# Reordering weight splits and softmax pieces in two attention stages of a two-block model

**Trace summary.** How to read it: one execution, slowest core, us unless ns; L and a number is a source line. 1 busy time by engine, 2 the same in 40 slices (tenths; PEclk the granted TensorE clock), 3 DMA queues, 4 the chain that set the end, 5 groups by cost and what they waited for, 6 DMA issues and landing times.

```text
span 1330.3 us, 22147 instructions
## 1 busy us (share of the span) xinstructions
PE 1265.7 (95%) x9122; PEld 1158.9 (87%) x9122; DVE 816.1 (61%) x1206; ACT 638.9 (48%) x950; POOL 120.4 (9%) x102
## 2 busy tenths in 40 slices
PE   6999999999999999799999999999899999999997
PEld 6879888789989888699999889896799998999996
DVE  5785554445868657866556666776464566544554
ACT  6464443444565454443444555643344454444443
POOL 0240000000014021500010000215100000000000
PEclk9999999999999999899999999999999999999999
DMA  9534688775564343435443546536205453555530
GB/s 319 163 100 155 237 276 300 255 261 161 168 195 133 104 151 125 128 128 158 150 136 116 172 125 191 143 112 230 87 33 190 161 188 127 190 190 190 190 128 32
DMA packets 164570, 219.46 MB, mean 165 GB/s; under 512 B 5400, under 2 KB 135286, under 8 KB 164342
## 3 DMA queue, kind: packets, MB, share of 16 engines
q1 hardware_dynamic: 162610, 215.88, 49.9%
q10 hardware_dynamic: 1860, 2.16, 0.6%
HBM read 216.19 MB, written 1.05 MB: 163 GB/s over the span
## 4 chain that ended last, share of the span: by engine, by line
PE 79%; DVE 11%; ACT 4%; DVEq 2%; issue 2%; DMA 1%; SPq 1%; ACTq 0%
PE bank L541 22%; PE bank L543 21%; PE bank L542 21%; DVE w_lo L532 3%; PE bank L604 2%; PE bank L1348 2%; PE bank L846 2%; PE bank L834 1%; PE bank L1327 1%; ACT w_hi L523 1%; DMA arena<-arena 1%; DMA arena<-in_vec_rows 1%; PE bank L863 1%; PE bank L854 1%; DVE arena L1146 1%
## 5 line engine op out<-in xcount | busy, mean ns | idle before, releaser
L532 DVE TENSOR_TENSOR w_lo<-w_raw,w_hi 128x1024 fp32r<-128x1024 f32 (+1 forms) x350 | 427.5, 1262 | 165.9 <-ACT w_hi L523 159.1
L541 PE MATMUL bank<-act_hi,w_hi 128*128 128x256 f32 x1744 | 503.5, 289 | 24.5 <-DVE w_lo L532 10.4
L542 PE MATMUL bank<-act_lo,w_hi 128*128 128x256 f32 x1744 | 497.5, 285 | 0.0
L543 PE MATMUL bank<-act_hi,w_lo 128*128 128x256 f32 x1744 | 497.3, 285 | 0.0
L523 ACT ACTIVATE w_hi<-w_raw 128x1024 fp32r<-128x1024 f32 (+1 forms) x350 | 348.3, 1040 | 88.5 <-PE bank L543 80.6
L541 PEld LDWEIGHTS bank<-act_hi,w_hi 128*128 128x128 f32 x1744 | 338.4, 194 | 39.1 <-issue 29.9
L542 PEld LDWEIGHTS bank<-act_lo,w_hi 128*128 128x128 f32 x1744 | 338.8, 194 | 0.8 <-issue 0.2
L543 PEld LDWEIGHTS bank<-act_hi,w_lo 128*128 128x128 f32 x1744 | 338.7, 194 | 0.0
L541 PE MATMUL bank<-w_hi,side_hi 128*128 128x512 f32 (+1 forms) x392 | 150.7, 384 | 3.0 <-DVE w_lo L532 3.0
L543 PE MATMUL bank<-w_hi,side_lo 128*128 128x512 f32 (+1 forms) x392 | 147.8, 377 | 0.0
L542 PE MATMUL bank<-w_lo,side_hi 128*128 128x512 f32 (+1 forms) x392 | 147.6, 377 | 0.0
(11 more groups left out here) (325 smaller groups left out, 1449.2 us busy)
## 6 DMA issues: line engine op xcount, KB each, us to landing
w_raw<-in_w_in SPq DMA_DIRECT2D x40, 1024.0 KB, 5.7
w_raw<-in_w_up SPq DMA_DIRECT2D x32, 1024.0 KB, 5.5
w_raw<-in_w_down SPq DMA_DIRECT2D x32, 1024.0 KB, 5.0
w_raw<-in_w_mod SPq DMA_DIRECT2D x24, 1024.0 KB, 5.3
w_raw<-in_w_ffn_in SPq DMA_DIRECT2D x22, 1024.0 KB, 5.1
w_raw<-in_w_gate SPq DMA_DIRECT2D x20, 1024.0 KB, 5.2
w_raw<-in_w_ffn_out SPq DMA_DIRECT2D x11, 1024.0 KB, 5.0
w_raw<-in_w_out SPq DMA_DIRECT2D x8, 1024.0 KB, 5.2
```

Source lines behind the costliest of these rows:

```text
L532: nc.vector.tensor_tensor(wlo[:, slot, 0:n], raw[:, st.slot(name), n * half:n * (half + 1)], whi[:, slot, 0:n].bitcast(F32), ALU.subtract) ...
L541: nc.tensor.matmul(o, ahi, bhi, start=start, stop=False, skip_group_check=True)
L542: nc.tensor.matmul(o, ahi, blo, start=False, stop=False, skip_group_check=True)
L543: return nc.tensor.matmul(o, alo, bhi, start=False, stop=stop, skip_group_check=True)
```

**Old kernel.**

- time, median of 3 runs (lowest to highest): 1331.35 us (1330.5 to 1332.08)
- the profiled execution: its own time, and its span: 1332.08 us, 1330.3 us
- TensorE busy: 1265.7 us (95%)
- VectorE busy: 816.1 us (61%)
- ScalarE busy: 638.9 us (48%)
- chain that ended last: TensorE, VectorE, ScalarE: 79%, 11%, 4%
- rounding of half a chunk on ScalarE (L523), mean: 1040 ns
- subtraction of half a chunk on VectorE (L532), mean: 1262 ns
- TensorE at L541 waiting for L532, whole span: 19.0 us, 13 times

**Task.**

```python
for i in range(DEPTH):                      # DEPTH = 2
    hn = rmsnorm(h, norm1[i])
    z = hn @ w_in[i]                        # pool input u, then q, k, v of 12 heads of 64
    u = z[..., :POOL_WIDTH]
    q, k, v = jnp.split(z[..., POOL_WIDTH:], 3, axis=-1)
    ...                                     # partial rotary on q and k
    pool_out = pool_mixer(u, pool_w[i], pool_scale[i])
    attn_out = dilated_mixer(q, k, v)       # 3 groups of 4 heads, each with its own window
    h = h + jnp.concatenate([pool_out, attn_out], axis=-1) @ w_out[i]
    ...                                     # feed-forward and a gated side input
# dilated_mixer, per group: softmax(q k^T / 8, masked) v and its log-sum-exp;
# the groups are then weighted by the softmax of their log-sum-exps.
```

**Modification.** In layer 0 the third set of scores goes ahead of v1 instead of behind it, and VectorE subtracts chunk 8 behind the second set of maxima and chunk 9 behind the third, each of them formerly ahead. On ScalarE both layers take one order: the second exponentials and the copy of v0 come before chunk 9 is rounded, then the third exponentials, the copy of v1, chunk 10 and the copy of v2. In layer 1 the orders of TensorE and VectorE stay.

```diff
@@ TensorE
                 scores(0 if layer == CTX_LAYER else 1)
                 b = C("v0")
                 project_tokens(pe, (layer, 7), b)
-                if layer == CTX_LAYER:
-                    scores(1)
+                scores(1 if layer == CTX_LAYER else 2)
                 b = C("v1")
                 project_tokens(pe, (layer, 8), b)
-                scores(2)
+                if layer == CTX_LAYER:
+                    scores(2)
                 b = C("v2")
                 project_tokens(pe, (layer, 9), b)
@@ ScalarE
                 split_hi(act, chunk(layer, 7))
                 exps(0, 4)
                 split_hi(act, chunk(layer, 8))
+                exps(4, 8)
+                values(0)
                 split_hi(act, chunk(layer, 9))
-                values(0)
-                exps(4, 8)
-                if layer != CTX_LAYER:
-                    values(1)
-                    split_hi(act, chunk(layer, 10))
                 exps(8, 12)
-                if layer == CTX_LAYER:
-                    values(1)
-                    split_hi(act, chunk(layer, 10))
+                values(1)
+                split_hi(act, chunk(layer, 10))
                 values(2)
@@ VectorE
                 rotated(5)
                 windows()
-                split_lo(dve, chunk(layer, 8))
+                if layer == CTX_LAYER:
+                    split_lo(dve, chunk(layer, 8))
                 maxima(4, 8)
-                split_lo(dve, chunk(layer, 9))
+                if layer != CTX_LAYER:
+                    split_lo(dve, chunk(layer, 8))
+                split_9 = lambda: split_lo(dve, chunk(layer, 9))
+                if layer == CTX_LAYER:
+                    split_9()
                 maxima(8, 12)
+                if layer != CTX_LAYER:
+                    split_9()
                 weights(0)
                 weights(1)
                 split_lo(dve, chunk(layer, 10))
```

**Effect.** Change in run time: +0.59%.

| | time, median | ratio to the kernel before (95% interval) |
|---|---|---|
| before | 1330.97 us | |
| changed | 1338.50 us (1338.27 to 1340.71) | 1.0059 (1.0042 to 1.0077) |

The change costs 7.5 us.

What follows compares the result with a forecast made beforehand. In both attention stages TensorE was taken as bound by VectorE's low halves, and VectorE by ScalarE's high halves. Terms 3.3 + 1.5 + 1.2 = +6.0 us gave 1337.3 us, range 1333.8 to 1340.0.

Steps and rivals of the forecast that it cites:

- Layer 1, the later start of v2: Layer 1, TensorE: chunk 9, rounded after the second exponentials and v0's copy, starts v2 3.3 us later, adding 3.3 us.
- VectorE would stand in line for that chunk: Layer 1: VectorE, in its old order, waits for chunk 9's rounding; part of the 3.3 us, no separate size.
- Layer 0, +1.5 us for the waits: Layer 0, TensorE: the 2.7 us wait for weights goes, about 4 us ahead of v2 comes; copies start quicker; net +1.5 us.
- VectorE's sum constant: Layer 0: VectorE's total work is unchanged, so chunk 9's subtraction ends near 86.5, instead of the maxima at 86.99.
- The low clock, +1.2 us: Behind both new waits: a clock drop costs up to 1.7 us each, less what the old one gives back; +1.2 us.
- The way in which it could have been faster: Layer 0's 2.7 us wait and slow stretch vanish, later context projections absorb layer 1's delay: near 1327.5 us; faster given 0.04.

**Why the prediction was right, and where it was off.**

The prediction said slower, 1337.3 us, a loss of 6.0 us; measured were 1338.5 us, a loss of 7.5 us. The main cause: the reordering lets TensorE stand idle for about 4 us ahead of v2 in both layers, and v2 behind such a stretch mostly runs at 1.2 GHz (behind five of the six such waits that the traces show left idle). Putting layer 1's rounding of chunk 9 back and filling layer 0's wait with useless products took the kernel to 1331.07 us, 1.0004 (0.9995 to 1.0013) of the time before.

- **Layer 1, the later start of v2: right.** The prediction reckoned from ScalarE's new order that the rounding of chunk 9 falls behind the second exponentials and v0's copy, and that v2 starts 3.3 us later. TensorE's wait there went from 0.67 to 4.00 us, 3.33 us more. (The terms that the prediction lists add up to 434.24 and not to the 434.4 it wrote; the trace has a gap of 0.17 us ahead of the rounding, which makes up the difference.) It also said that VectorE would stand in line for that chunk; it stood 3.87 us, the last 2.6 us of them with its next scores ready. The Trainium skill, "TensorE: Matmul & The Clock Gate", section "Architectural detail: the array is 16× 32×32, not 1× 128×128", says that ScalarE and VectorE are strict FIFO, that is, take their instructions in program order only; this trace agrees, since VectorE spent those 2.6 us ahead of ready work. TensorE had nothing behind v2 that gives the time back: this move alone, on the kernel before, took it to 1336.01 us (1.0044, 1.0032 to 1.0056).
- **Layer 0, +1.5 us for the waits: the right place, but too small.** The prediction held VectorE's sum constant, so that the subtraction of chunk 9 ends where the maxima ended. It ended at 84.87 us in an execution that ran 1.69 us ahead (second scores at 63.72 against 65.41 us), thus at 86.6 us on the old clock against 86.5 us foretold. The wait ahead of v2 was 3.63 us. But v2 began at 85.6 us on the old clock where the prediction's own figures put it at 84.7 to 85 us, and it took the old start of the transposes as 89.3 us where the trace has 89.09 us. So the transposes moved by 2.3 us instead of 1.2 us. That the whole stage grew by only 1.28 us in the profiled execution is no confirmation of the 1.5 us: 1.0 us came back behind the transposes, where the clock was 1.00 and not 0.66, and the prediction had counted that under the clock. The 1.31 us wait ahead of v1 was not foreseen; VectorE, which now subtracts chunk 8 behind the second maxima, released it. Putting only chunk 9's subtraction back ahead of the third maxima took the kernel to 1340.1 us: the wait moves to the transposes.
- **The low clock, +1.2 us: too small, and near the profile by luck.** The prediction priced it from the one drop in the old profile, at up to 1.7 us each, less what the old one gives back. In layer 1, v2 took 8.09 us instead of 5.91, so 2.2 us, and it was slow (8.03 to 8.34 us) in all three profiles where the 4.0 us wait was left idle. Less the 1.0 us of the old slow stretch this is 1.1 us, near the forecast, but only because layer 0 had no drop in that execution. In layer 0 the drop struck some executions and not others: 5.83 us for v2 in the changed kernel's profile, 8.16 us when layer 1's rounding was put back and 8.43 us when products stood in layer 1's wait alone, behind waits of 3.63, 3.64 and 3.64 us; that is 2.3 and 2.6 us more. With seven useless products in each wait, v2 took 5.85 and 5.95 us and the kernel 1334.48 us (1.0030, 1.0018 to 1.0041), about half of the loss.
- **The way in which it could have been faster did not occur.** That VectorE would reach the weights early enough to delete layer 0's old wait was half true, since the 2.75 us wait ahead of the transposes went; but more than that came back ahead of v1 and v2. Nothing in the context projections absorbed layer 1's delay: they began at 441.18 us against 438.05 us in an execution whose scores ahead of v2 had ended 2.39 us earlier (428.08 against 430.47 us), so 5.5 us later.

Ahead of the experiments I held that layer 1 carries nearly all of the loss. That fell: with its rounding put back the kernel still took 1335.16 us. The changed kernel's own profile had hidden layer 0's part: that execution, at 1336.95 us the quickest, met no low clock there.

One thing stays open. Layer 1's part alone (+0.44%) and what is left without it (+0.38%) add to more than the whole (+0.59%). The intervals are wide enough to hold this. By the traces the two layers together lose 5.5 + 1.3 = 6.8 us in an execution without the drop in layer 0 and 5.5 + 3.1 = 8.6 us in one with it, and the measured 7.5 us lies between; how often the drop struck in the timed executions no run shows.

**What to carry to other kernels.**

When several in-order engines feed one, moving a producer's step later on one of them can delay every engine behind it in the chain, even those with other work ready: follow the one piece (here a chunk's rounding, its subtraction, its product) across all engines before counting a wait as removed. An idle stretch of TensorE may have to be priced twice: here as the wait (3.3 us in layer 1) and as the slower products behind it (2.2 us). And one profile shows whether the second price was paid in that execution only; compare the same products' length in several profiles.

**What the runs showed of the hardware.**

The drop of TensorE's clock was not tied to the program alone. Behind layer 0's wait ahead of v2, with the same program up to there, it came in two of three executions: v2 took 8.16 and 8.43 us behind waits of 3.64 us each and 5.83 us behind one of 3.63 us. It is the same far from the change, about 339 us into the span, where TensorE waits 1.40 us in every trace. In the kernel before, the clock was low behind that wait, and the products up to the next matmul of line L1388 took 346.40 - 339.77 = 6.63 us (the last line is the window from 335 to 345 us, with 0.83 of the clock):

```profile
339.77 0.43 PE L541 MATMUL bank<-act_hi,w_hi 128*128 128x256 f32 x1 [1.40 <-DVE act_lo L2170]
...
346.40 0.59 PE L1388 MATMUL bank<-arena,consts_sb 128*128 128x256 f32 x2
...
335.00:345.00 10.00, 8.20 (x55) 7.78 (x54) 9.35 (x16) 5.80 (x8) 0.00 (x0) 0.83 0.49 150
```

In the changed kernel the same products took 344.54 - 339.37 = 5.17 us:

```profile
339.37 0.39 PE L541 MATMUL bank<-act_hi,w_hi 128*128 128x256 f32 x1 [1.40 <-DVE act_lo L2166]
...
344.54 0.60 PE L1388 MATMUL bank<-arena,consts_sb 128*128 128x256 f32 x2
...
335.00:345.00 10.00, 8.20 (x65) 7.52 (x63) 9.34 (x16) 5.41 (x7) 0.00 (x0) 1.00 0.44 141
```

So this one stretch is worth 1.5 us between two executions; it was slow in three of the eight traces of this case, so the drop came behind a wait of 1.40 us, too. The executions of the changed kernel lie between 1336.95 and 1340.71 us. The Trainium skill, "TensorE: Matmul & The Clock Gate", section "What's actually happening", says that activity releases the throttle, and that the number of slow matmuls at a kernel's start differs from run to run. This case agrees with the first as far as it goes: in all four places where useless products filled the wait, v2 ran at 2.4 GHz (5.85 to 6.02 us). The difference from run to run shown here, 8.16 against 5.83 us, stands in the middle of the kernel.

A float32 product of 128x128 by 128x256 stands in the trace as two matmuls and took 6.31 us / 14 = 0.45 us, where one product of v2's split weights takes 5.95 us / 48 = 0.12 us.
